# A two-layer hybrid decoder trunk: when each cast weight slab is stored, and how long two norm rows serve as a slab buffer

## What was changed

The table STORE_AT goes. Every slab is cast by its first load only, is stored to `ws` at its first use (the first layer-0 q and k/v slabs by a call of `store` at the end of their use in stage 1's projections), and every later load reads `ws`. The buffer SL_KV (norm rows 4 and 5) stays a slab buffer through stage 2 and is retired at stage 3 instead of stage 2; the load of rows 4 and 5 moves in stage 3 from tile 5 of the route projections to tile 1 of `pb`. The prefetch of the next block's rows into `stg` moves in stage 2 from route tile 10 to 12.

```diff
@@ -379,7 +379,6 @@
         slab_seq += [(l, S_WO), (l, S_WO + 1)]
 
 
-    STORE_AT = {(l, k): 0 if k >= S_RA or (l == 1 and k < S_VB) else 1 for l in range(2) for k in range(N_SLAB)}
     uses = {}
     use_no = []
     for k in slab_seq:
@@ -416,20 +415,23 @@
         slot = free.popleft()
         slot_of.append(slot)
         o = slotv[slot][:, 0:width(s)]
-        if use_no[n] > STORE_AT[l, s]:
+        if use_no[n] > 0:
             dma("sp", o, ws[l][s][:, 0:width(s)], (("cvt", l, s),), RK(slot), ("ring", slot))
         else:
             dma("pool", o, wpk[l, s][:, 0:width(s)], GATE.get(n, ()), RK(slot), ("ringc", slot))
 
     stored = set()
+
+    def store(l, s, slot):
+        stored.add((l, s))
+        dma("sp", ws[l][s][:, 0:width(s)], slotv[slot][:, 0:width(s)], RK(slot), (("cvt", l, s),), ("cst", l, s))
 
     def acquire(l, s, ahead=0):
         n = wst["cur"] + ahead
         assert slab_seq[n] == (l, s), (slab_seq[n], l, s)
         slot = slot_of[n]
-        if use_no[n] == STORE_AT[l, s] and n not in stored:
-            stored.add(n)
-            dma("sp", ws[l][s][:, 0:width(s)], slotv[slot][:, 0:width(s)], RK(slot), (("cvt", l, s),), ("cst", l, s))
+        if use_no[n] == 0 and (l, s) not in stored:
+            store(l, s, slot)
         return slot
 
     def give(slot):
@@ -518,7 +520,9 @@
             run_hooks(hooks, ("q", c))
         if s == 0:
             wst["cur"] += 1
-        elif s > 1:
+        elif s == 1:
+            store(l, S_Q, SL_Q)
+        else:
             release()
 
     def region_kv(s):
@@ -544,6 +548,7 @@
         if s == 0:
             wst["cur"] += 1
         elif s == 1:
+            store(l, S_KV, SL_KV)
             give(SL_KV)
         else:
             release()
@@ -704,7 +709,7 @@
 
     def lnin_before(s, hooks):
         load, stats, apply = lnin_parts(s)
-        hook(hooks, ("r", 10), lambda: (load(0), load(1)))
+        hook(hooks, ("r", 12 if s - 1 in PAIRS else 10), lambda: (load(0), load(1)))
         hook(hooks, ("q", 1), lambda: stats(0))
         hook(hooks, ("pa", 1), lambda: apply(0))
         hook(hooks, ("pa", 3), lambda: apply(1))
@@ -1020,12 +1025,12 @@
             hook(hooks, ("r", 2), lambda: load_rows(3))
             hook(hooks, ("q", 2), lambda: resid_bias(1))
         if s == 2:
-            retire(SL_KV)
             retire(SL_STG)
             for j in range(4):
                 hook(hooks, ("u", j), (lambda j: lambda: transposes(j, 3))(j))
         if s == 3:
-            hook(hooks, ("r", 5), lambda: (load_rows(4), load_rows(5)))
+            retire(SL_KV)
+            hook(hooks, ("pb", 1), lambda: (load_rows(4), load_rows(5)))
         if s > 1:
             third_hooks(s - 2, hooks, *THIRD.get(s, ()))
         if s == NS - 1:
```

## What the kernel has to compute

```python
x = _layernorm(x, ln_in_g, ln_in_b)
for l in range(DEPTH):                       # DEPTH 2, D_MODEL 1024
    h = einsum('bsd,dc->bsc', x, w_in[l]) + b_in[l]
    q, k, v, g_a, u_b, v_b, g_b, r_a, r_b = _split_cols(h)
    y_a = _swa_sinks(q, k, v, sinks[l]) * silu(g_a)        # window 128, 8 heads of 64
    y_b = _chunked_sgu(gelu(u_b), gelu(v_b), ...) * silu(g_b)
    merged = sigmoid(r_a) * (y_a @ p_a[l]) + sigmoid(r_b) * (y_b @ p_b[l])
    out = merged @ w_out[l] + b_out[l]
    x = _layernorm(ALPHA * x + out, ln_g[l], ln_b[l])
```

## Baseline

| What | Before |
|---|---|
| Median of 3 runs | 3554.02 us |
| The profiled execution: own time / span of its slowest core | 3556.13 us / 3554.5 us |
| Busy share of PE, DVE, ACT, POOL | 96%, 65%, 51%, 39% |
| Chain that ended last: PE at L248 / DMA ring<-wpk | 88% / 1% |
| q0, software_dynamic (the casting loads): packets, MB, share of 16 engines | 5472, 38.28, 6.9% |
| ring<-wpk, 1024 KB, x29: median from issue to landing | 13.5 us |
| ring<-ws, 1024 KB, x368: median from issue to landing | 5.0 us |

### Profiler output for the unedited kernel

The page is one execution under the profiler, slowest core; times in us unless marked ns, Lnnn a source line. Parts: engine busy times, 40 slices in busy tenths (PEclk is TensorE's granted clock), DMA queues, the critical chain, the costliest instruction groups (busy, mean ns, idle before and its releaser), DMA issues.

```text
span 3554.5 us, 61689 instructions; the slowest of 8 cores (3531.3 to 3554.5 us)
## 1 busy us (share of the span) xinstructions
PE 3400.5 (96%) x18320; PEld 1596.8 (45%) x18320; DVE 2316.1 (65%) x4993; ACT 1814.9 (51%) x4059; POOL 1396.1 (39%) x1284
## 2 busy tenths in 40 slices
PE   5999889989999999999999999999999999999997
PEld 2444334434444444444444444444444444444443
DVE  3675665646766666766676666666667667666667
ACT  4455345635456445465445465455555554555543
POOL 1343243533245333452344432444134533255343
PEclk9999999999999999999999999999999999999999
DMA  9666875564444445354454444553445534455342
GB/s 183 157 163 115 223 177 184 172 178 160 160 165 171 163 149 186 136 174 146 168 194 152 147 147 161 197 184 130 149 149 190 184 137 156 154 170 192 137 137 108
DMA packets 97095, 577.77 MB, mean 163 GB/s; under 512 B 11010, under 2 KB 11266, under 8 KB 41348
## 3 DMA queue, kind: packets, MB, share of 16 engines
q1 hardware_dynamic: 90580, 535.08, 43.2%
q0 software_dynamic: 5472, 38.28, 6.9%
q10 hardware_dynamic: 720, 0.46, 0.1%
HBM read 550.18 MB, written 61.87 MB: 172 GB/s over the span
## 4 chain that ended last, share of the span: by engine, by line
PE 91%; DVE 3%; issue 2%; DMA 2%; ACT 2%; POOL 1%; DVEq 0%; SPq 0%; ACTq 0%; POOLq 0%
PE ps L248 88%; PE ps L495 2%; PE ps L894 2%; DMA ring<-wpk 1%; DVE gbT L259 1%; POOL xres L259 1%; DVE tRa L269 0%; DVE sm_i L269 0%; ACT xT L256 0%; ACT Pq L868 0%; ACT L868 0%; DVE nmx L861 0%; DMA xres<-x 0%; DVE ps L858 0%; DVE xres L269 0%
## 5 line engine op out<-in xcount | busy, mean ns | idle before, releaser
L248 PE MATMUL ps<-xT,ring 128*128 128x512 bf16 x8080 | 1875.1, 381 | 36.5 <-DMA ring<-wpk 30.0
L248 PEld LDWEIGHTS ps<-xT,ring 128*128 128x128 bf16 x8080 | 782.9, 98 | 965.5 <-issue 83.7
L259 POOL TENSOR_TENSOR xres<-xres,gb 128x512 f32<-128x512 f32 x762 | 987.5, 1300 | 206.9 <-ACT xres L256 124.5
L259 POOL TENSOR_TENSOR Pq<-Pq,rcp 128x512 bf16<-128x512 bf16 x256 | 261.4, 1042 | 1030.2 <-DVE rcp L881 836.3
L868 ACT ACTIVATE Pq<-ps,nmx 128x128 bf16<-128x128 f32 x1024 | 370.8, 374 | 314.1 <-DVE nmx L269 311.6
L248 PE MATMUL ps<-ring,tRb 128*128 128x512 bf16 x2016 | 443.6, 380 | 12.0 <-DMA ring<-wpk 9.7
L248 PEld LDWEIGHTS ps<-ring,tRb 128*128 128x128 bf16 x2016 | 196.3, 98 | 245.2 <-issue 20.0
L256 ACT ACTIVATE xres<-xres,sm_p 128x1024 f32<-128x1024 f32 (+1 forms) x129 | 155.6, 1218 | 273.5 <-DVE sm_p L269 270.5
L248 PE MATMUL ps<-ring,xT 128*128 128x128 bf16 (+1 forms) x1920 | 286.9, 300 | 0.0
L259 POOL TENSOR_TENSOR sm_p<-sm_p,neghalf 128x2 f32<-128x2 f32 (+1 forms) x66 | 45.7, 692 | 552.9 <-DVE sm_p L263 543.4
L248 PE MATMUL ps<-gbT,ring 128*128 128x512 bf16 x1024 | 256.0, 379 | 0.0
(11 more groups left out here) (117 smaller groups left out, 3773.2 us busy)
## 6 DMA issues: line engine op xcount, KB each, us to landing
ring<-ws SPq DMA_DIRECT2D x368, 1024.0 KB, 5.0
xres<-x SPq DMA_DIRECT2D x64, 512.0 KB, 8.1
y<-xres SPq DMA_DIRECT2D x60, 512.0 KB, 5.3
ring<-wpk POOLq DMA_DIRECT2D x29, 1024.0 KB, 13.5
stg<-x SPq DMA_DIRECT2D x56, 512.0 KB, 5.6
ws<-ring SPq DMA_DIRECT2D x25, 1024.0 KB, 10.8
ring<-ws SPq DMA_DIRECT2D x28, 512.0 KB, 3.7
gb<-gbr SPq DMA_DIRECT2D x6, 512.0 KB, 12.3
```

The source lines that it names most:

```text
L248: P.add("pe", lambda e: e.matmul(out, lhsT, rhs, start=start, stop=stop), reads, writes)
L259: P.add(eng, lambda e: e.tensor_tensor(out=out, in0=in0, in1=in1, op=op), reads, writes)
```

## Forecast, written ahead of the run

The prediction took TensorE to bound the kernel, with the change acting only in the first 800 us. Sum: 3554 - 38 - 5 + 6 = 3517 us, in 8 of 10 cases between 3502 and 3538 us.

## On the chip

Change in run time: -1.0%.

The kernel became 1% faster: the ratio of the times is 0.9898, 95% interval 0.987 to 0.9927. Two runs took 3516.74 and 3518.27 us, against 3554.02 us before. Executions in which the cores of one die were granted a clearly lower clock are left out of times and ratios, but a slightly lower one stays in and moves the slowest core too (in six of the nine executions behind the ratio of the kernel whose copies GpSimd loads), so the table of the experiments also gives the median core of the die that ended first, taken as the median over all executions of a kernel.

A forecast was written before the change was run, and what follows sets the result against it.

The forecast's parts named there:

- The second casts give back 38 us: Middle slabs' second loads near 539 and 768 us: SyncE loading stored copies instead of GpSimd casts wins back 38 us.
- The fifth buffer gives 5 us: At 400 us, before a first cast that stays: one more buffer starts such loads a slab earlier, gaining 5 us.
- The early stores cost 6 us of new waits: Ten stores move forward, six into the first stage where DMA is at 0.97: 6 us of new waits.
- The slower end: Stages 0 and 2: six first casts slowed by early stores cost 10 us each, about 3570 us; chance of slower 0.06.

## Looking back

### Why the prediction was right

The change made the kernel faster, with a ratio of 0.9898 (0.987 to 0.9927), to 3517 us, because before it TensorE stood still twice, 18.0 us near 530 us and 12.0 us near 760 us on the slowest core, for a weight slab whose casting load GpSimd issued late. The buffer at the second place came free at 741.8 us; GpSimd worked through its queued norm operations first, issued the load at 755.5 us, and the slab was usable at 768.4 us. Now the stored copy is loaded by SyncE, which has no such work, and both waits are 0 on all eight cores. Three kernels show the cause. With the norm work put behind the loads and nothing else changed in the old kernel, the waits fell to 0.4 to 6.4 us and 0.0 to 2.1 us although every cast stayed. With the new kernel's copies loaded by GpSimd in the old place, they were back at 6.9 to 8.7 and 4.3 to 6.5 us. With the casts put back as well, they were 10.5 to 12.7 and 8.2 to 11.5 us. On the median core, which gained 30.6 us in all, issuing the copies in the old place costs 11.4 us and casting in that place another 7.7 us. The two do not simply add up from either side: the old kernel gained 19.6 us from the new order alone, with its long casts kept. So the late place is what costs, and a longer load makes it dearer. The remaining 11.5 us of the change, which stay even with the second casts back in their late place, come from the earlier stores and the buffer that serves one stage longer (the fifth buffer) together.

Point by point:

- *The second casts give back 38 us.* Right. On the slowest core the same instruction (a weight load of TensorE, counted from the start) gains 37.2 us between 500 and 805 us: it went from 6.4 to 43.6 us ahead. All of TensorE's waits there fell by 31.5 us, from 36.0 to 4.5 us. The other 6 us or so go with the granted clock, as the prediction had counted: over the 50 us from 500 and from 750 us it rose from 0.76 to 0.97 and from 0.86 to 1.00, and right behind the 18.0 us wait TensorE had done 14 matmuls in the 5 us from 540 us at a clock of 0.54, then 25 in the next 5 us at 1.00. The named cause, a cast queued behind norm work, is the one that the runs bear out.
- *The fifth buffer gives 5 us.* Of the right size. The trace shows a step of 8.5 us near 400 us on the slowest core and 6.4 us on the median core. But with the fifth buffer alone taken away the median core lost only 2.4 us (3515.2 against 3512.8 us), the slowest core some 4 us (3521.3 to 3522.1 us against 3516.7 and 3518.3 us). Between 2 and 5 us is what the runs allow; the rest of that step changes from one execution to the next.
- *The early stores cost 6 us of new waits.* Wrong in size. At 375 us, with six extra stores in the first stage and four in the third, the median core was 0.4 us behind and the slowest 1.1 us. The DMA share from 50 to 100 us rose from 0.97 to 1.02, but TensorE was busy there for 40.5 us as before (40.4 us). The prediction also missed that the old late stores had a price: one of them held GpSimd for 15.0 us ahead of the 18.0 us wait, which became 2.2 us once the stores were moved and the casts left. That the store did it rests on the times of the two engines (it landed 0.5 us before GpSimd went on, and so on four other cores), not on a run that moves it alone.
- *Not foreseen:* the slowest core gives back 4 us of its 43.6 after 805 us, in many small waits (on the row maxima that VectorE computes in attention 21.7 us against 17.9 before, on ScalarE's exponentials 7.0 against 11.4); its cause stays open. The time came out at 3517 us as forecast, but that it did so to the microsecond is luck: the stores cost some 5 us less than counted, and about 5 us behind the steps were lost that nobody had counted.
- *The slower end* (early stores delaying first casts, 3570 us) did not come. The casts and stores that remain do take longer to land (medians of 18.2 and 15.1 us against 13.5 and 10.8 us), but TensorE waited for casts only 6.1 us in the first 900 us, against 39.7 us before.

The gain in time is larger than the gain of a typical core. In the profiled executions the cores ended between 3531.3 and 3554.5 us before and between 3510.4 and 3515.2 us after: waits that differ from core to core (0.0 to 9.7 us near 400 us, 11.9 to 20.8 us near 530 us) are paid by the slowest, and with them gone the spread closes.

The Trainium skill, page "DMA: Bandwidth & Descriptors", section "SWDGE vs HWDGE vs iDMA", says that a DMA can cast only when GpSimd issues it, while plain transfers go to the hardware queues; the traces agree as far as they go: with ten casts fewer the queue q0, software_dynamic, moved 28.31 MB instead of 38.28 MB. The same page, section "Latency and other measured facts", gives about 1 us to the first byte for GpSimd's path and 0.6 us for the hardware path. That difference of 0.4 us is not what moving these loads was worth: with the copies issued by GpSimd in the old place TensorE waited 4.3 to 8.7 us each time.

### What to carry to other kernels

A DMA that an engine issues between its own operations starts when the engine gets there, not when the buffer is free (here at 755.5 us instead of 741.8 us): compare the issue in the engine's timeline with the end of the last reader, and the difference is the most that reordering can bring the load forward. The reverse holds too: a load whose buffer is not free yet holds the work behind it (15.0 us here). A load that can be issued by a queue without other work should be, above all where it follows a block of norm work. For a time that the slowest core sets, a wait that varies between cores (here 11.9 to 20.8 us) costs more than its mean.

### What the runs showed of the hardware

With two waits of 18.0 and 12.0 us gone TensorE gained 37.2 us over that stretch, some 6 us of it because the granted clock had fallen with them: a mean of 0.76 and 0.86 of the upper of its two levels (1.2 and 2.4 GHz) over the 50 us around them, 0.97 and 1.00 without. Ten more stores by 375 us, on DMA engines that were already busy for 0.97 of the 50 us from 50 us, moved TensorE by 0.4 us in the median of the cores. With a copy of 1 MB issued by GpSimd TensorE went on 7.0 us after the issue, with the cast at the same place 10.9 us after.
